# The residual additions of a ConvFFN, shared between VectorE and a ScalarE copy plus GpSimd

### What does this kernel compute?

```python
D_MODEL, D_FF, CONV_WIDTH = 1024, 2816, 3

def causal_dwconv(u, prev, w):
    T = u.shape[1]
    full = jnp.concatenate([prev.astype(u.dtype), u], axis=1)
    out = full[:, 0:T] * w[0]
    for j in range(1, CONV_WIDTH):
        out = out + full[:, j:j + T] * w[j]
    return out, full[:, T:]

# in trunk_layer, after attention and mixing:
    hn2 = rms_norm(x, norm2)
    ua, ub = jnp.split(hn2 @ ffn_up, 2, axis=-1)
    ua_c, ffn_new = causal_dwconv(ua, ffn_prev, ffn_conv_w)
    x = x + (jax.nn.silu(ua_c) * ub) @ ffn_down
# everything is float32; a last rms_norm of x gives the outputs y
```

### Which lines change?

In all turns but the last the down products of the odd eighths (d = 1, 3, 5, 7, in acc(1)) are copied from PSUM by ScalarE into one of two new SBUF buffers, and GpSimd adds the buffer to x. VectorE adds the even eighths as before. The down products of the last block of inner features are all added by VectorE. On ScalarE the four copies stand between the Silu and the high part of the down weights; on GpSimd the four additions stand between the product with ub and the low part of the down weights. The waits follow: the semaphore `added` counts VectorE's additions (four a turn), `carried_ok` the copies, `added_odd` GpSimd's additions.

```diff
+    at_out = At(nc, r2.at, Map.TOTAL)
     out = r2("ffn_states_out", [18, FF])
-    EARLY = KB
+    carried = [at_out(f"ffn_down_carried{x}", [128, TW]) for x in range(2)]
+    ODD = KB // 2
+    LAST = ODD * FB
...
         down, added = sem("down"), sem("added")
+        carried_ok, added_odd = sem("carried"), sem("added_odd")
...
                         if not first:
-                            pe.wait_ge(added, EARLY + 8 * j - 9 + slot)
+                            pe.wait_ge((added, carried_ok)[slot], ODD * j)
                             pe.wait_ge((ua_copied, ub_copied)[slot], j)
...
                     for d in range(KB):
-                        if d >= 2:
-                            pe.wait_ge(added, EARLY + 8 * j + d - 1)
+                        if d >= 2 and ahead:
+                            pe.wait_ge((added, carried_ok)[d % 2], ODD * (j + 1) + d // 2)
+                        elif d >= 2:
+                            pe.wait_ge(added, LAST + d - 1)
                         elif ahead:
                             pe.wait_ge((ua_copied, ub_copied)[d], j + 2)
                         else:
-                            pe.wait_ge(added, EARLY + 8 * j - 1 + d)
+                            pe.wait_ge((added, carried_ok)[d], ODD * (j + 1))
...
             @block.scalar
             def _(act):
+                def carry(j):
+                    for d in range(1, KB, 2):
+                        act.wait_ge(down, 8 * j + d + 1)
+                        act.wait_ge(added_odd, ODD * (j + 1) + d // 2 - 1)
+                        act.activation(tri(carried[d // 2 % 2][:]), core.acc(1), ACT.Copy).then_inc(carried_ok, 1)
+
...
                     act.activation(s[:], u[:], ACT.Silu).then_inc(silued, 1)
+                    if not first:
+                        carry(j - 1)
...
                     pool.tensor_tensor(h[:], s[:], ub[:], ALU.mult).then_inc(h_ok, 1)
+                    if not first:
+                        add_odd(j - 1)
                     split_lo(2, 3 * j + (3 if last else 5))
...
+                def add_odd(j):
+                    for d in range(1, KB, 2):
+                        pool.wait_ge(carried_ok, ODD * (j + 1) + d // 2 + 1)
+                        pool.wait_ge(added_odd, ODD * j + d // 2 + 1)
+                        pool.tensor_tensor(core.x[:, d, :], core.x[:, d, :], carried[d // 2 % 2][:], ALU.add)\
+                            .then_inc(added_odd, 1)
...
                 def add(j, last=False):
                     for d in range(KB):
+                        if d % 2 and not last:
+                            continue
                         dve.wait_ge(down, 8 * j + d + 1)
-                        dve.wait_ge(added, EARLY + 8 * j + d - 7)
+                        if last:
+                            dve.wait_ge((added, added_odd)[d % 2], LAST - ODD + d // 2 + 1)
+                        else:
+                            dve.wait_ge(added, ODD * j + d // 2 + 1)
                         x = tri(core.x[:, d, :])
                         dve.tensor_tensor(x, x, core.acc(d % 2), ALU.add).then_inc(added, 1)
```

More of the change, by code:

```diff
@@ L2152, in _ @@
                 collect(FB - 1, False)
-                pe.wait_ge(added, EARLY + 8 * FB)
+                pe.wait_ge(added, LAST + KB)
                 pe.wait_ge(states_ok, FB)
@@ L2197, in _ @@
                 for k in range(KB):
-                    act.wait_ge(added, EARLY + 8 * (FB - 1) + k + 1)
+                    act.wait_ge(added, LAST + k + 1)
                     after(act, totalled, k - 1)
@@ L2277, in add @@
                         total_up(dve, KB - 1, core.total, (s, ub)[(KB - 1) % 2], squared, totalled)
-                dve.memset(p6[:, 0, 0:2], 0.0).then_inc(added, EARLY)
-                dve.wait_ge(added, EARLY)
+                dve.memset(p6[:, 0, 0:2], 0.0).then_inc(added, ODD)
+                dve.memset(p6[:, 1, 0:2], 0.0).then_inc(carried_ok, ODD)
+                dve.memset(p6[:, 2, 0:2], 0.0).then_inc(added_odd, ODD)
+                dve.wait_ge(added, ODD)
                 fetch_taps(0)
```

### What does the profiler show before the change?

The page is one execution under the profiler, slowest core; times in us unless marked ns, Lnnn a source line. Parts: engine busy times, 40 slices in busy tenths (PEclk is TensorE's granted clock), DMA queues, the critical chain, the costliest instruction groups (busy, mean ns, idle before and its releaser), DMA issues. The chain is left out here.

```text
span 2280.3 us, 29199 instructions
## 1 busy us (share of the span) xinstructions
PE 2085.8 (91%) x11501; PEld 1874.6 (82%) x11501; DVE 1213.0 (53%) x1886; ACT 521.3 (23%) x725; POOL 602.4 (26%) x327
## 2 busy tenths in 40 slices
PE   3888999999994999878799998899999999999995
PEld 3754999999993566445499998899999999999995
DVE  3444767999967677422300422554555545455555
ACT  3242111211112454312301121322121112212112
POOL 0315233222213000013213431532333333233320
PEclk6958999999997699757755898999999999999997
DMA  6105111222300000005543630111111111111102
GB/s 214 34 24 157 38 33 53 68 82 85 91 3 20 1 1 1 0 28 195 163 123 111 201 117 18 56 40 43 55 37 46 37 46 42 41 55 37 46 9 89
DMA packets 130301, 144.71 MB, mean 63 GB/s; under 512 B 15740, under 2 KB 110300, under 8 KB 129811
## 3 DMA queue, kind: packets, MB, share of 16 engines
q1 hardware_dynamic: 113192, 77.29, 11.7%
q0 software_dynamic: 11920, 46.35, 6.2%
q10 hardware_dynamic: 5120, 20.11, 2.5%
HBM read 124.26 MB, written 19.13 MB: 63 GB/s over the span
## 5 line engine op out<-in xcount | busy, mean ns | idle before, releaser
L226 PE MATMUL ps<-act_hi,w_hi 128*128 128x358 f32 (+1 forms) x2136 | 478.9, 333 | 21.4 <-POOL act_lo L453 15.8
L226 PE MATMUL ps<-act_hi,w_lo 128*128 128x358 f32 (+1 forms) x2136 | 470.1, 328 | 0.0
L226 PE MATMUL ps<-act_lo,w_hi 128*128 128x358 f32 (+1 forms) x2136 | 470.0, 328 | 0.0
L226 PEld LDWEIGHTS ps<-act_hi,w_hi 128*128 128x128 f32 (+1 forms) x2136 | 368.7, 190 | 27.9 <-issue 17.2
L226 PEld LDWEIGHTS ps<-act_hi,w_lo 128*128 128x128 f32 (+1 forms) x2136 | 370.9, 190 | 0.8
L226 PEld LDWEIGHTS ps<-act_lo,w_hi 128*128 128x128 f32 (+1 forms) x2136 | 370.8, 190 | 0.9
L2273 DVE TENSOR_TENSOR xt<-xt,ps 128x1074 f32<-128x1074 f32 x176 | 224.1, 1273 | 170.3 <-PE ps L226 162.0
L2208 POOL TENSOR_TENSOR w_lo<-w_raw,w_hi 128x1024 fp32r<-128x1024 f32 x64 | 153.7, 2401 | 495.3 <-ACT w_hi L2093 495.3
L537 POOL TENSOR_TENSOR w_lo<-w_raw,w_hi 128x1024 fp32r<-128x1024 f32 (+1 forms) x59 | 148.0, 2513 | 301.7 <-ACT w_hi L532 301.7
L1030 DVE TENSOR_SCALAR_CACHE_REDUCE count_junk<-scores,candidate 128x384 uint8<-128x384 f32 (+6 forms) x217 | 200.9, 990 | 0.0
L226 PE MATMUL ps<-ffn_inner_hi,w_hi 128*128 128x358 f32 x528 | 124.1, 343 | 8.0 <-POOL ffn_inner_lo L2224 6.1
(11 more groups left out here) (324 smaller groups left out, 2825.8 us busy)
## 6 DMA issues: line engine op xcount, KB each, us to landing
w_raw<-in_ffn_up SPq DMA_DIRECT2D x44, 512.0 KB, 4.2
w_raw<-in_w_in SPq DMA_DIRECT2D x32, 512.0 KB, 3.8
w_raw<-in_ffn_down SPq DMA_DIRECT2D x22, 512.0 KB, 5.1
x_save<-xt SPq DMA_DIRECT2D x1, 4296.0 KB, 13.0
mix_b<-row ACTq DMA_DIRECT2D x8, 537.0 KB, 3.3
sig_a<-row ACTq DMA_DIRECT2D x8, 537.0 KB, 2.9
sig_a_in<-sig_a ACTq DMA_DIRECT2D x8, 537.0 KB, 3.9
mix_b_in<-mix_b ACTq DMA_DIRECT2D x8, 537.0 KB, 5.1
```

The lines of the kernel that those rows point to most:

```text
L226: last = pe.matmul(core.acc(out_set)[0:rows, c, :], w(k), b(k)[:, c * CH:(c + 1) * CH], start=(k == 0 and n == 0), stop=(k == kblocks - 1 ...
```

### What were the times without the change?

| what | before |
|---|---|
| measured time, median of 3 runs | 2286.59 us (2279.52 to 2288.3) |
| span of the profiled execution | 2280.3 us |
| PE busy (matmuls) | 2085.8 us, 91% |
| DVE busy | 1213.0 us, 53% |
| ACT busy | 521.3 us, 23% |
| POOL busy | 602.4 us, 26% |
| DVE additions of down products (L2273) | 176 of 1273 ns, 224.1 us |
| granted TensorE clock, 1450 to 2240 us | 1.00 |

### Faster or slower?

Run time went up by 0.54%.

In 20 runs each (the kernel before's include the three of the table above), the changed kernel took 2285.73 us (median, 2275.91 to 2300.59) and the kernel before 2275.48 us. The ratio is 1.0054, with a 95% interval of 1.0029 to 1.0079: slower, by about 10 to 12 us. A second comparison on another occasion, of 12 runs against 35, gave 1.0046 (1.0012 to 1.008).

A forecast was written before the change was run, and what follows sets the result against it. TensorE was taken to set the pace in the FFN loop, waiting only for even banks; 1 to 4 us in the loop and about 2.6 us in the last turn summed to plus 4 to 7 us: 2291 us, range 2284 to 2300.

The forecast's parts named there:

- moving the odd additions would win nothing: FFN loop, down products: only even banks cost TensorE time, odd banks free into slack, so nearly all 16.4 us of waits stay.
- the 0.2 us of the forecast: Odd banks in the FFN loop: a ScalarE copy of 1.07 us replaces an addition of 1.27 us, freeing them 0.2 us earlier.
- The even banks keep their VectorE addition with the same start and length: FFN loop, even down products: VectorE's additions were to begin and last as before, so nearly all 16.4 us of waits stay.
- the copy of product 5 would wait for GpSimd: FFN loop: with two carried buffers, this copy starts 0.3 to 0.4 us late, adding 1 to 4 us over 20 turns.
- the last turn would cost about 2.6 us: Last turn: additions ahead of the last down weights' split make GpSimd's chain, for which TensorE waits, end about 2.6 us later.
- The sum: Whole kernel: the added costs in the loop and last turn come to plus 4 to 7 us, giving 2291 us.
- The most likely outcome: Whole kernel: a time within 0.5% of the kernel before, given a chance of 0.81.
- The rival, GpSimd additions of 3.06 us beside VectorE: FFN loop: product 5's copy waits another 0.54 us a turn, about 2302 us; slower by over 0.5% had chance 0.13.

### Why was the prediction right and where it failed?

The changed kernel was 0.54% slower (interval 0.29 to 0.79%), some 10 to 12 us. The main cause is not work that was moved but the order of instructions ahead of VectorE's additions: in the loop, a register instruction that works out the second wait's value now carries the wait for the down product, and the addition starts 0.30 us behind the start of TensorE's next product in place of 0.20 (0.11 to 0.13 us after the signal that its own product is done, in place of 0.02). This falls on the bank that TensorE waits for, four times in each of some 20 turns, and is worth about 8 us: with the two waits swapped and nothing else, a turn went from 36.60 back to 36.19 us and the stretch from the first up product to the last down products from 788.25 to 780.36 us, against 778.35 before. The remaining 2 us come from the copy and the addition that stand ahead of the last low parts.

- **That moving the odd additions would win nothing: right.** The step was that only the even bank of each pair costs TensorE time, and that the odd one's release comes earlier into slack. Over the same stretch TensorE waits 88 times for VectorE before and after, and never for a ScalarE copy. With the two waits swapped, and the last turn's copy and addition of product 7 placed behind the low parts, the stretch is 778.41 us against 778.35: 138 us less work on VectorE (1213.0 to 1075.5) is worth nothing, since TensorE doesn't lack VectorE's time; it waits for the time from one product's end to its bank's release. The odd release came less early than the 0.2 us of the forecast: the copy is 0.2 us shorter, but three of the four began 0.10 us after their product, where the additions had begun after 0.02.
- **"The even banks keep their VectorE addition with the same start and length": this step failed.** The length stayed 1.27 us; the start moved 0.1 us. The diff shows the cause: the semaphore `added` now counts four a turn, so its value is no longer the same expression as that of `down`. In the kernel before, it was equal by the choice of EARLY = 8. Raising that constant to 9 in the unchanged kernel lengthened the turn from 36.20 to 36.56 us and the time by 0.39% (0.04 to 0.74%). The Trainium skill, Perfetto Trace Analysis, section "Per-engine timelines", bears on this: it puts the semaphore wait of an instruction that only the sequencer runs in the sequencer itself, ahead of the next decode, while a VectorE instruction waits in a queue behind which the sequencer goes on. By that rule an addition behind a waiting register instruction is decoded only after the product is done. The traces agree, with 0.30 and 0.29 us where the register instruction waits for the product and 0.20 us where the addition does.
- **That the copy of product 5 would wait for GpSimd, at 1 to 4 us in all: this step failed.** The additions were priced at 2.52 us from a product of the same shape, and take 2.09 us. In one turn of the changed kernel the first addition, which has to free a buffer for the copy of product 5, ended at 1829.86 us and product 5 was done at 1830.24, so the copy waited for TensorE only:

```profile
1830.34 1.07 ACT L2172 ACTIVATE ffn_down_carried<-ps 128x1074 f32<-128x1074 f32 x1 [2.22 <-PE ps L226]
```

  In every turn this copy began at most 0.10 us after its product, as that of product 1 did. So it did at the old pace, with the two waits swapped, and TensorE never waited for a carried copy. This term is zero.
- **That the last turn would cost about 2.6 us: right in kind, mis-sized.** It is 2.0 us: TensorE's wait for the last low part went from 6.1 to 8.1. Placing the copy and the addition of product 7 behind that low part brought it back to 6.1.
- **The sum.** Plus 4 to 7 us was forecast, and 9.9 us are in the stretch. A term of zero was counted as 1 to 4 us, and a term of about 8 us was not seen. The measured 2285.73 us lies in the range of 2284 to 2300 us in part by luck: the kernel before took 2275.48 us in the 20 runs and 2286.59 in the three that the forecast started from. From 2286.59 us the measured ratio gives 2298.9, near the upper end of the range. The most likely outcome was said to be within 0.5% of the kernel before; the ratio of 1.0054 lies just outside that, with an interval on both sides of the edge.
- **The rival, GpSimd additions of 3.06 us beside VectorE: did not happen.** They took 2.09 us.

### What carries over to other kernels?

Moving work off an engine that is busy half the time is worth nothing if TensorE waits only for the latency of a release, and anything put ahead of the last turn's critical part is paid once, in full.

### What did the runs show of the hardware?

- A wait carried by a VectorE register instruction ahead of the addition costs about 0.1 us more than the same wait on the addition itself: the addition began 0.11 to 0.13 us after the semaphore's update against 0.02. Carried by an EVENT_SEMAPHORE, in the last turn with the waits swapped, it was 0.09 us.
- ScalarE shows the same: in the changed kernel the copies whose wait for the product is on a register instruction began 0.10 us after the update, and those that carry it themselves 0.02 us.
- GpSimd's addition of 128 by 1,074 float32 in place took 2.09 us, while its product of the same shape took 2.51 and its subtraction into an fp32r tile 2.54. Which of operation, operands and output makes the difference wasn't tried.
- A VectorE copy of only 19 elements for each partition (the taps) took 2.38 us before, when it started beside a GpSimd instruction and ended with it (first pair of rows), and 0.70 us now (mean 705 ns), when it ended with GpSimd's third addition (second pair):

```profile
1824.22 2.41 POOL L2208 TENSOR_TENSOR w_lo<-w_raw,w_hi 128x1024 fp32r<-128x1024 f32 x1 [6.49 <-ACT w_hi L2093]
...
1824.27 2.38 DVE L2265 COPY ffn_taps<-ffn_conv_w_and_states 128x19 f32 x1
```

```profile
1831.85 2.09 POOL L2246 TENSOR_TENSOR xt<-xt,ffn_down_carried 128x1074 f32<-128x1074 f32 x1
```

```profile
1833.27 0.70 DVE L2288 COPY ffn_taps<-ffn_conv_w_and_states 128x19 f32 x1
```

  Before, the copy ends at 1826.65 us and GpSimd's instruction at 1826.63; now GpSimd's addition ends at 1833.94 and the copy at 1833.97. The additions from PSUM took 1274 ns on average in the changed kernel and 1273 before, though GpSimd works beside more of them now. The Trainium skill, SBUF — State Buffer, section "Who interferes with whom", says that a VectorE copy can contend with GpSimd for a shared port pair, held for a whole instruction, and that a VectorE instruction with at most one SBUF input, outside the modes that use two ports, does not. The ends of the copies and the length of the additions agree. It cost no time here, as the copy has ten microseconds to spare.
